# Tile boundary of a gathered expert layer: the next tile's products run on the held rows, and another engine drains the sum

### What is the reference?

```python
expert = i1 * N_KEYS + i2                      # [token, 128 slots], by top-k of the scores
def block(args):
    xt, et, gt = args                          # 128 tokens, D = 1024
    u = jnp.take(expert_u, et, axis=0)
    act = jax.nn.gelu(jnp.einsum('tkd,td->tk', u, xt), approximate=False) * gt
    return jnp.einsum('tk,tkd->td', act, jnp.take(expert_v, et, axis=0))
...
h = layer_norm(DN_ALPHA * h + ffn, ln2_g[l], ln2_b[l])
```

### What does the change do?

VectorE no longer drains the sum at the boundary. It multiplies the gates, then starts at once on the next tile's products, reading the rows from `h1n` in half slots 0 to 6. ScalarE copies the sum out of PSUM (`drain`). VectorE takes its statistics after half slot 4, the factors after 5, copies `h1n` to `h1c` after 6, and norms after 7. TensorE turns the gates before the seed, and makes the norm's rows after the first weighted step instead of before it. Pieces 0 to 12 of the next tile's mixing part move to later half slots.

```diff
-VECTOR_ALL = [6, 7, 9, 10, 11, 13, 14, 16, 17, 19, 20, 22, 23, 25, ...
+VECTOR_ALL = [8, 9, 10, 11, 13, 14, 16, 17, 18, 20, 21, 22, 23, 25, ...
+SUM_AT, ROWS_AT = 4, 6
...                                                  # TensorE
+                def turn_gates():
+                    pe.wait_ge(g_w, 1)
+                    pe.sem_inc(g_w, -1)
+                    nc.tensor.transpose(b0[:, 0:P], gl[:, :], ident).then_inc(g_wT, 1)
                 def seed():
+                    turn_gates()
                     pe.wait_ge(g_accfree, 1)
                     ...
-                    pe.wait_ge(g_w, 1)
-                    pe.sem_inc(g_w, -1)
-                    nc.tensor.transpose(b0[:, 0:P], gl[:, :], ident).then_inc(g_wT, 1)
...
-                def segment(t, ahead, behind):
+                def segment(t, ahead):
                     seed()
-                    if behind:
-                        norm_rows(2, t_ln)
                     for s in range(USEG):
-                        if s == 3 and behind:
+                        if s == 4:
                             boundary_rows()
                         ...
                         weighted(t - 1, s)
+                        if s == 0:
+                            norm_rows(2, t_ln)
...                                                  # ScalarE
+                def drain():
+                    act.wait_ge(g_accps, 1)
+                    act.sem_inc(g_accps, -1)
+                    nc.scalar.copy(pre[:, :], acc_ps[:, :]).then_inc(s_act, 1)
+                    act.wait_ge(s_act, 1)
+                    act.sem_inc(s_act, -1)
+                    act.sem_inc(g_accfree, 1)
+                    act.sem_inc(g_drained, 1)
-                def weights():
+                def weights(behind=True):
                     ...
                     nc.scalar.activation(gl[:, :], dots[:, :], ACT.Gelu).then_inc(g_gelu, 1)
+                    if behind:
+                        drain()
                     act.wait_ge(g_wT, 1)
...                                                  # VectorE
-                def boundary(behind, more):
-                    if behind:
-                        finish_sum()
+                def scale_gates():
                     dve.wait_ge(g_gelu, 1)
                     dve.sem_inc(g_gelu, -1)
-                    nc.vector.tensor_tensor(gl[:, :], gl[:, :], egate[:, :], ALU.mult).then_inc(g_w, 1)
-                    if behind:
-                        statistics(pre, st2, t_root_in)
-                    if more:
-                        dve.wait_ge(g_seed, 1)
-                        dve.sem_inc(g_seed, -1)
-                        next_rows()
-                    if behind:
-                        norm_factors(st2, t_root, t_norm_in)
+                    nc.vector.tensor_tensor(gl[:, :], gl[:, :], egate[:, :], ALU.mult).then_inc(s_dve, 1)
+                    ...
+                    dve.sem_inc(g_w, 1)
...
-                def segment(t, ahead, behind):
-                    boundary(behind, True)
+                def segment(t, ahead):
+                    scale_gates()
                     next_gates()
-                    for s in range(USEG):
-                        dot(t, 4 * s)
-                        dot(t, 4 * s + 1)
-                        if s == 1 and behind:
+                    for half in range(2 * USEG):
+                        rows = h1n[:, :] if half <= ROWS_AT else h1c[:, :]
+                        dot(t, 2 * half, rows)
+                        dot(t, 2 * half + 1, rows)
+                        if half == SUM_AT:
+                            statistics_of_sum()
+                        elif half == SUM_AT + 1:
+                            norm_factors(st2, t_root, t_norm_in)
+                        elif half == ROWS_AT:
+                            seeded()
+                            next_rows()
+                        elif half == ROWS_AT + 1:
                             norm()
                         if ahead:
-                            at(VECTOR_ALL, 2 * s, t + 1)
-                        dot(t, 4 * s + 2)
-                        dot(t, 4 * s + 3)
-                        if ahead:
-                            at(VECTOR_ALL, 2 * s + 1, t + 1)
+                            at(VECTOR_ALL, half, t + 1)
```

More of the change, by code:

```diff
@@ L52 @@
 SCALAR_AT = [1, 2, 6, 8, 11, 14, 17, 19, 21, 23, 25, 27, 30, 31, 34, 37, 38, 40, 42, 43, 46, 48, 50] + VECTOR_AT[23:]
-VECTOR_ALL = [6, 7, 9, 10, 11, 13, 14, 16, 17, 19, 20, 22, 23, 25, 26, 27, 29, 30, 31, 32, 33, 35, 36] + [38] * 8 + [
+VECTOR_ALL = [8, 9, 10, 11, 13, 14, 16, 17, 18, 20, 21, 22, 23, 25, 26, 27, 29, 30, 31, 32, 33, 35, 36] + [38] * 8 + [
     43, 44, 46, 47, 48, 49, 50, 51, 52, 53, 54, 55, 56, 57, 58, 59, 60, 61, 62]
@@ L778, in build @@
         g_accfree = sem("g_accfree")
+        g_drained = sem("g_drained")
         g_tile = sem("g_tile")
@@ L1333, in _ @@
                 with pe.Fori(0, T - 3) as t:
-                    segment(t + 2, True, True)
-                segment(T - 1, False, True)
+                    segment(t + 2, True)
+                segment(T - 1, False)
                 seed()
@@ L1494, in at @@
                         piece(n, t)
-                def segment(t, ahead, behind):
+                def segment(t, ahead):
                     weights()
-                    if behind:
-                        root()
-                        norm()
+                    root()
+                    norm()
                     for s in range(USEG):
@@ L1535, in _ @@
                 act.sem_inc(g_zero, -1)
-                weights()
+                weights(False)
                 for s in range(VSEG):
@@ L1547, in _ @@
                 with act.Fori(0, T - 3) as t:
-                    segment(t + 2, True, True)
-                segment(T - 1, False, True)
+                    segment(t + 2, True)
+                segment(T - 1, False)
+                act.wait_ge(t_free, 1)
+                act.sem_inc(t_free, -1)
                 weights()
@@ L1940, in piece, with dot @@
                         dve.sem_inc(b_fexT_read, 1)
-                def dot(t, c):
+                def dot(t, c, rows=h1c[:, :]):
                     dve.wait_ge(g_u[c % NU], u_arrived(t, c))
-                    ins = nc.vector.tensor_tensor_reduce(out=U[:, c % NU, :], in0=U[:, c % NU, :], in1=h1c[:, :], scale=1.0,
+                    ins = nc.vector.tensor_tensor_reduce(out=U[:, c % NU, :], in0=U[:, c % NU, :], in1=rows, scale=1.0,
                                                          scalar=0.0, op0=ALU.mult, op1=ALU.add, accum_out=dots[:, c:c + 1])
@@ L1949, in dot, with statistics_of_sum @@
                         ins.then_inc(g_ufree[c // 2 % (NU // 2)], 1)
[L1951 to L1958, removed]
+                def statistics_of_sum():
+                    dve.wait_ge(g_drained, 1)
+                    dve.sem_inc(g_drained, -1)
+                    statistics(pre, st2, t_root_in)
                 def next_rows():
@@ L1969, in next_gates, with seeded @@
                     dve.sem_inc(s_dve, -1)
-                def boundary(behind, more):
-                    if behind:
-                        finish_sum()
+                def scale_gates():
                     dve.wait_ge(g_gelu, 1)
                     dve.sem_inc(g_gelu, -1)
-                    nc.vector.tensor_tensor(gl[:, :], gl[:, :], egate[:, :], ALU.mult).then_inc(g_w, 1)
-                    if behind:
-                        statistics(pre, st2, t_root_in)
-                    if more:
-                        dve.wait_ge(g_seed, 1)
-                        dve.sem_inc(g_seed, -1)
-                        next_rows()
-                    if behind:
-                        norm_factors(st2, t_root, t_norm_in)
+                    nc.vector.tensor_tensor(gl[:, :], gl[:, :], egate[:, :], ALU.mult).then_inc(s_dve, 1)
+                    dve.wait_ge(s_dve, 1)
+                    dve.sem_inc(s_dve, -1)
+                    dve.sem_inc(g_w, 1)
+                def seeded():
+                    dve.wait_ge(g_seed, 1)
+                    dve.sem_inc(g_seed, -1)
                 def norm():
@@ L2044, in _ @@
                     at(VECTOR_AT, 2 * s + 1, 1)
-                boundary(False, True)
+                scale_gates()
+                seeded()
+                next_rows()
                 for half in range(2 * USEG, 2 * (USEG + VSEG)):
@@ L2056, in _ @@
                 with dve.Fori(0, T - 3) as t:
[L2057 to L2068, removed]
+                    segment(t + 2, True)
+                segment(T - 1, False)
+                scale_gates()
+                for _ in range(2):
+                    statistics_of_sum()
+                    norm_factors(st2, t_root, t_norm_in)
+                    norm()
         b.close()
```

### What did one profiled run look like?

The page is one execution under the profiler, slowest core; times in us unless marked ns, Lnnn a source line. Parts: engine busy times, 40 slices in busy tenths (PEclk is TensorE's granted clock), DMA queues, the critical chain, the costliest instruction groups (busy, mean ns, idle before and its releaser), DMA issues. The chain is left out here.

```text
span 3796.5 us, 32899 instructions
## 1 busy us (share of the span) xinstructions
PE 2177.1 (57%) x9905; PEld 1091.9 (29%) x9905; DVE 2134.4 (56%) x4918; ACT 371.6 (10%) x688; POOL 2191.0 (58%) x2079
## 2 busy tenths in 40 slices
PE   6999967644643665366625773466536663333355
PEld 4665745203311421133202430142114320000111
DVE  4342477746677546764575557655676557444400
ACT  2321133001000100010001000110001000000000
POOL 0000046756765576576666666667766776777665
PEclk9999989766776777677756776676757775556567
DMA  8423168988988899899999899889989998999997
GB/s 280 137 75 110 48 219 304 347 290 316 371 320 291 290 400 361 310 338 368 369 333 335 336 390 350 316 320 403 363 304 343 369 356 306 363 360 367 353 361 308
DMA packets 399087, 1184.40 MB, mean 312 GB/s; under 512 B 54625, under 2 KB 122546, under 8 KB 397874
## 3 DMA queue, kind: packets, MB, share of 16 engines
q0 software_dynamic: 294912, 1073.87, 76.0%
q1 hardware_dynamic: 39106, 69.39, 5.1%
q10 hardware_dynamic: 64880, 38.84, 3.6%
HBM read 1162.00 MB, written 19.96 MB: 311 GB/s over the span
## 5 line engine op out<-in xcount | busy, mean ns | idle before, releaser
L1944 DVE CUSTOM_DVE_ANT_0 U<-U,h1c 128x1024 f32<-128x1024 f32 x1024 | 1228.4, 1226 | 700.3 <-DMA U<-in_expert_u,eidx 546.8
L879 POOL DMA_INDIRECT U<-in_expert_u,eidx x1024 | 1086.7, 1061 | 468.7 <-issue 287.6
L1256 PE MATMUL bank<-V,Zb 128*32 128x512 f32 x3712 | 728.0, 898 | 940.2 <-DMA V<-in_expert_v,eidxT 822.7
L887 POOL DMA_INDIRECT V<-in_expert_v,eidxT x832 | 900.8, 1083 | 476.7 <-POOLq L885 234.8
L1256 PEld LDWEIGHTS bank<-V,Zb 128*32 128x32 f32 x3712 | 144.5, 142 | 1424.2 <-issue 1422.4
L261 PE MATMUL bank<-V,U 128*128 128x387 f32 (+2 forms) x1056 | 317.0, 460 | 11.0 <-PEq L259 10.8
L909 POOL COPY eidx<-eidx_n 128x128 uint32<-128x128 uint32 x8 | 2.9, 357 | 478.0 <-POOLq L908 478.0
L261 PEld LDWEIGHTS bank<-V,U 128*128 128x128 f32 x1056 | 202.0, 194 | 116.2 <-issue 19.5
L1062 PE MATMUL bank<-wq,arena 128*128 128x512 f32 x448 | 213.5, 636 | 10.5 <-PEq L1188 6.4
L1019 PE MATMUL bank<-arena 128*128 128x512 f32 x224 | 126.2, 712 | 42.6 <-PEq L1171 19.7
L899 POOL DMA_INDIRECT V<-in_expert_v,eidxT x96 | 93.8, 977 | 60.7 <-POOLq L898 32.2
(11 more groups left out here) (266 smaller groups left out, 2554.7 us busy)
## 6 DMA issues: line engine op xcount, KB each, us to landing
arena<-in_w_out SPq DMA_DIRECT2D x56, 512.0 KB
U<-in_w_in ACTq DMA_DIRECT2D x36, 512.0 KB, 3.9
U<-in_expert_u,eidx POOLq DMA_INDIRECT x1024
V<-in_expert_v,eidxT POOLq DMA_INDIRECT x928
raw<-proj_dram SPq DMA_DIRECT2D x8, 1344.0 KB
wq<-in_w_query SPq DMA_DIRECT2D x4, 2048.0 KB, 15.6
proj_dram<-U ACTq DMA_DIRECT2D x42, 192.0 KB, 1.9
xin<-in_x SPq DMA_DIRECT2D x8, 512.0 KB, 5.7
```

The lines of the kernel that those rows point to most:

```text
L879: pool.indirect_dma_start(U[:, c % NU, :], None, expert_u[0], rows(ap=eidx[:, e, c:c + 1], axis=0)).then_inc(g_u[c % NU], 16)
L887: pool.indirect_dma_start(V[:, c % NV, :], None, expert_v[0], rows(ap=eidxT[:, e, token:token + 1], axis=0)).then_inc(g_v[c % NV], 16)
L1256: last = nc.tensor.matmul(acc_ps[NSTEP * j:NSTEP * j + NSTEP, 512 * n:512 * n + 512], Zb[:, i // 4 % 2, i % 4, j, NSTEP - 1 - i:2 * NSTEP ...
L1944: ins = nc.vector.tensor_tensor_reduce(out=U[:, c % NU, :], in0=U[:, c % NU, :], in1=h1c[:, :], scale=1.0, scalar=0.0, op0=ALU.mult, op1=A ...
```

### How long did it take before?

| what | value |
|---|---|
| median of 3 runs | 3809.28 us (3781.8 to 3829.82) |
| the profiled execution | 3798.28 us, span 3796.5 us |
| VectorE busy | 2134.4 us (56%) |
| GpSimd busy | 2191.0 us (58%) |
| TensorE matmul busy | 2177.1 us (57%) |
| ScalarE busy | 371.6 us (10%) |
| gather queue | 294912 packets, 1073.87 MB, 76.0% of the DMA engines' span |

### What was predicted before the run?

The prediction took the stream of row gathers to bound the eight-tile part. Seven boundaries at 1.1 to 3.5 us gave 8 to 25 us; it took 16 us off 3809, likeliest 3793 us, 8 times in 10 between 3752 and 3826.

### Faster or slower?

Slower: a run takes 1.4% more time than it did.

| | median of 10 runs | lowest to highest |
|---|---|---|
| before | 3807.73 us | 3781.8 to 3829.82 us |
| changed | 3882.51 us | 3831.35 to 3907.69 us |

The changed kernel takes 1.0137 of the time before, 95% interval 1.0086 to 1.0188: it is slower, by about 52 us on 3808. (The ratio leaves out the longest runs, the medians in the table do not.) Its profiled execution took 3857.09 us, span 3855.3 us, 58.8 us more than the span of before.

What follows compares the result with a forecast made beforehand.

Steps and rivals of the forecast that it cites:

- a term for the boundary: At each of the seven tile boundaries with a sum behind them: 1.1 to 3.5 us gained, 8 to 25 us in all.
- the moved pieces: Pieces 0 to 12, in half slots 8 to 23 instead of 6 to 23: a pull against the gain.
- VectorE did start some 13 us earlier: At the boundary: VectorE starts the new tile's products right after the gates, about 2406 instead of 2418.55, some 12 us earlier.
- the 2.43 us wait for a V buffer: After the boundary: GpSimd's 2.43 us wait for a V buffer, counted as time the gathers lose later by VectorE's pause.
- the 1.1 us that the DMA engines missed: At 2432, after the boundary: DMA engines missed 0.14 of 8 us, 1.1 us, counted as lost by VectorE's pause.
- VectorE's pause was mostly hidden: Just after a tile boundary: the pause is mostly hidden behind next-tile gathers already issued into free buffers.
- a DMA share of 0.99: Just after a tile boundary: DMA engines busy 0.99 of the time while VectorE did only 1.06 us of work.
- 6 us in each of five tiles (3840 us): Strongest way to a slower kernel: 6 us more in each of five tiles, boundary gives nothing, about 3840 us.
- a denser chain of pieces: Half slots 8 to 23: a denser chain of handshakes there can cost what the boundary gives.
- DMA share 0.83: The stretch where pieces 0 to 12 now sit: the DMA engines already reach only 0.83 there.
- GpSimd's wait for the next tile's indices: Before the boundary's pause: GpSimd stood 7.09 us for the indices; the pieces behind it, half slots 43 to 62, are not moved.

### Why was the prediction wrong?

The prediction was 3793 us (3752 to 3826), a gain of 16 us; measured was a ratio of 1.0137, a loss of about 52 us. The 0.90 that it gave to a time within 2% came true, but by another path than the one it named.

(A half slot is one of 64 steps of a tile, with two of VectorE's 128 products; a piece is a part of the next tile's work that a table puts behind a half slot.)

**The main cause, and the step that failed.** The prediction's sum had a term for the boundary and none for the moved pieces; it took them only as a doubt. The loss comes from the later half slots of the first pieces of the next tile's mixing part, which the change moved to make room for its boundary. With the table alone changed the kernel took 1.0103 of the time before; with the new boundary and the old table (the boundary's later tasks two half slots earlier to make room) it took 0.9995; with the new boundary and only pieces 0 and 1 moved later, both to half slot 8, it took 1.0232. In the trace the changed kernel loses 10.1 us in each of five tiles, behind pieces 0 to 3: VectorE gets TensorE's scores 11.6 to 22.2 us after the first transpose (4.0 to 4.6 before), then TensorE reaches its V rows late, and GpSimd waits for buffers.

**That the boundary gives 1.1 to 3.5 us for each of seven, 8 to 25 us in all: too much.** The new boundary with the old table measured between 13 us faster and 8 us slower (ratio 0.9995, 0.9967 to 1.0022). Only the low end of the forecast, 8 to 13 us, is left possible, and the 16 us that it took are not. (Of the seven boundaries six are followed by products, so the seventh could give nothing this way.) VectorE did start some 13 us earlier, as forecast, but the gathers for half slot 12 were issued 71.6 us into the tile, before 71.7. What failed here is the pricing of the 2.43 us wait for a V buffer and of the 1.1 us that the DMA engines missed. Both go away at their place, and the tile does not get ahead, because rows then come no faster: in the changed kernel VectorE waits 7.21 and 6.08 us for them right after the boundary. The prediction took VectorE's earlier work as free for GpSimd, and it is not. A gather takes 0.94 us to issue while VectorE is idle and 1.26 us on average beside one of its products, so the four V gathers behind the boundary take 1.33 us each instead of 0.94, and the U gather behind them goes out 11.6 us into the tile instead of 10.0. That is 1.6 us at each boundary against the 1.1 to 3.5 us hoped for. How much of the missing gain it explains was not tested. The view of the prediction that VectorE's pause was mostly hidden was right.

**That the row gathers bound the kernel, read from a DMA share of 0.99: half right.** The order and pace of the gathers do set the tiles' time, but their bytes do not set it alone. With half the bytes the kernel before took 0.9889 of its time: GpSimd waited 100 us less in front of its gathers, and took some 112 us more to issue them. The pace is that of GpSimd's issue, one gather every 1.24 us (0.94 us and 0.30 us in front of it) while buffers are free, and of the waits between. A high DMA share was read as the limit, and halving the bytes did not lift it.

**That the moved pieces can cost what the boundary gives, with 6 us in each of five tiles (3840 us) as the strongest way to a slower kernel: right in kind, mis-sized, and given too little weight.** It was 10.1 us in each of five tiles, with nothing measurable from the boundary to set against it, and the prediction gave a slowdown of this kind less weight than the gain. The reason given, a denser chain of pieces in a stretch that was already poor, was wrong as well: with pieces 0 to 12 at their old gaps, all two half slots later, the kernel took 1.0186. It is the start that counts. The row that it read (DMA share 0.83) stands 99 to 149 us into the tile, behind the place of the loss (56 to 88 us). No row was read for piece 0. In the five tiles of the loop it would have looked harmless, with TensorE's signals 4.0 to 4.6 us behind the first transpose; but in the tile ahead of the loop the kernel before has them 17.5 us behind it, a warning that the place was touchy.

**That GpSimd's wait for the next tile's indices is not touched: right.** It was 7.09 us before, 7.08 us after.

What stays open is why TensorE's signals come late. Two things are shown: moving one copy on GpSimd some 10 us earlier, and nothing else, makes them up to 19.1 us late in the kernel before and costs 0.9%; halving the gathers' bytes in the changed kernel brings them back in time in only two of five tiles. Moving the copy later in the changed kernel (1.0081) missed the place that it has in the kernel before in four of five tiles, so whether a pause there would cure them was not tested. The link from late signals to lost time is read from the trace and was not switched off by itself. It is also not one to one: with the table alone, one tile lost time between half slots 12 and 16 with the scores on time (4.7 us).

### What carries over to other kernels?

A change that makes room for itself by moving something else is two changes. Build each alone: here the part that was meant did nothing that could be measured, and the side effect was the whole result. Before pricing a wait that goes away, ask what the next transfer waits for; if that is the pace of the issuing engine, an earlier consumer only waits longer. Ask too whether the engine that now works earlier slows the one that issues. And a DMA share near 1 is no proof that bytes bound a kernel: halve them once and see, and see what the halving does to the issue itself.

### What did the runs show of the hardware?

- A gather of 128 rows costs GpSimd 1.24 us of issue (0.94 us and 0.30 us in front of it) with rows of 4 KB and 1.25 us with rows of 2 KB, in the median. With 2 KB rows the mean rate fell from 312 to 171 GB/s and the time by only 1.1%.
- The issue takes longer beside VectorE's products: 1.26 us on average instead of 0.94 with 4 KB rows, and 1.41 us instead of 0.95 with 2 KB rows. Behind the six boundaries the first four V gathers took 0.94 us each in the kernel before, where VectorE ran no products yet, and 1.33 us in the changed kernel.
- TensorE's semaphore events can lie far behind its matmul records: 14.7 us for four scores. In the tile shown, the next weighted step signalled 0.87 us after the scores, though its matmuls are recorded over 3.49 us, so the signals seem to have been held and passed on together. The Trainium skill ("SBUF — State Buffer", "Who interferes with whom") states that DMA never contends with a compute engine for the SBUF. The runs do not contradict it: with half the bytes the signals were still late in three of five tiles, so the traffic is at least not all of it.
- The lateness depends on what GpSimd does around that moment. A copy of 128 x 128 indices, taken from beside piece 0 and put some 10 us earlier, made the same pieces late and the kernel 0.9% slower.
